# Expert weights in 22 places instead of 19, four units fetched one by one

## The diff under test

There are 22 places. Only units 12 and 13 share, with 2 and 3; all others have a place of their own (units 14 to 23 in places 12 to 21). Units 2, 3, 12, 13, 22 and 23 are fetched one by one, the others in pairs. Places 18 and 19 lie in memory that nothing uses in the first block ("tail"), and are filled right after the first six loads of the mixer's weights. Place 17 is filled behind the second row norm, 20 and 21 where 17 and 18 were. The routing's small arrays move over buffers that are not in use then, and the scratch for DMA descriptors is set to 1024 bytes.

```diff
-EXPERT_SLOTS = 19
-SHARED_FROM = 2
+EXPERT_SLOTS = 22
+SECOND_IN = {12: 2, 13: 3}
-TOGETHER = [(u, u + 1) for u in range(0, 16, 2)] + [(19, 20), (21, 22)]
-EXPERT_LOADS = sorted(TOGETHER + [(16,), (17,), (18,), (23,)])
-BLOCKS = TOGETHER + [(16, 17), (18, 23)]
+TOGETHER = [(u, u + 1) for u in range(0, 22, 2)]
+ALONE = sorted([22, 23, *SECOND_IN, *SECOND_IN.values()])
+EXPERT_LOADS = sorted([units for units in TOGETHER if units[0] not in ALONE] + [(u,) for u in ALONE])
+BLOCKS = TOGETHER + [(22, 23)]
 def slot_of(u):
-    return u if u < EXPERT_SLOTS else u - EXPERT_SLOTS + SHARED_FROM
+    return SECOND_IN[u] if u in SECOND_IN else u if u < min(SECOND_IN) else u - len(SECOND_IN)
...
     sp.wait_ge(*F.at("y_lo", 3))
-    load(16, 0)
+    fill(16)
     for unit in OUT_SPLIT:
-        load_after(unit)
+        fill_after(unit)
         if unit == "out.1.0":
-            load(18, 0)
+            fill(21)
     sp.wait_ge(*B.filled("route"))
-    load(17, 0)
+    fill(20)
+    sp.wait_ge(*F.at("n2.ss", 2))
+    fill(17)
     for units in EXPERT_LOADS:
-        if units[0] >= EXPERT_SLOTS:
+        if units[0] in SECOND_IN:
             load_when_read(0, units, 0)
...
-    total = 33684
+    total, n_tail = 33064, 4704
...
+            def fill_free():
+                for slot in (18, 19):
+                    expert_load(sp, m, experts_landed, w_experts, first_in(slot), 0)
             load_units(sp, U1, m.ring, lambda i: w_first[i],
-                       after_first=lambda: sp.dma_start(m.first_area, first).then_inc(F.sem("params"), 16))
+                       after_first={2: lambda: sp.dma_start(m.first_area, first).then_inc(F.sem("params"), 16),
+                                    SLOTS - 1: fill_free})
...
-            sp.wait_ge(M["used"], turns * LOADS + SHARED_FROM)
+            sp.wait_ge(M["used"], turns * LOADS + 2)
...
             def last_experts(i):
-                if i == SHARED_FROM:
-                    sp.wait_ge(M["used"], turns * LOADS + EXPERT_SLOTS + SLOTS - SHARED_FROM)
+                if i == min(SECOND_IN.values()):
+                    sp.wait_ge(M["used"], turns * LOADS + max(SECOND_IN) + 1)
...
-    nc = bacc.Bacc("TRN2", target_bir_lowering=False, num_devices=1)
+    nc = bacc.Bacc("TRN2", target_bir_lowering=False, num_devices=1, dynamic_dma_scratch_size=1024)
```

More of the change, by code:

```diff
@@ L506, in project_rows, with expert_load @@
                 mm.then_inc(U.parts_sem, 1)
+def expert_load(sp, m, landed, experts, u, quad):
+    block = [u in units for units in BLOCKS].index(True)
+    at = BLOCKS[block].index(u) * UNIT
+    sp.dma_start(m.expert_slots[slot_of(u)], experts[quad, block, :, at:at + UNIT]).then_inc(landed[landing(u)], 16)
 def load_units(sp, U, ring, source, ring_read=None, after_first=None, wait_too=None):
@@ L521, in load_units @@
         sp.dma_start(ring[U.slots[i]], source(i)).then_inc(U.landed_sems[U.slots[i]], 16)
-        if i == 2 and after_first is not None:
-            after_first()
+        if after_first is not None and i in after_first:
+            after_first[i]()
 def first_scalar(act, step, m, ps, B, U, F):
@@ L1279, with first_in @@
 GATE, UP, GATHER, TURN, SUM, DOWN = 0, 1, 2, 4, 5, 6
-EXPERT_SLOTS = 19
-SHARED_FROM = 2
+EXPERT_SLOTS = 22
+SECOND_IN = {12: 2, 13: 3}
 UP_UNIT, DOWN_UNIT, LOADS = KT, 2 * KT, 3 * KT
-TOGETHER = [(u, u + 1) for u in range(0, 16, 2)] + [(19, 20), (21, 22)]
-EXPERT_LOADS = sorted(TOGETHER + [(16,), (17,), (18,), (23,)])
-BLOCKS = TOGETHER + [(16, 17), (18, 23)]
+TOGETHER = [(u, u + 1) for u in range(0, 22, 2)]
+ALONE = sorted([22, 23, *SECOND_IN, *SECOND_IN.values()])
+EXPERT_LOADS = sorted([units for units in TOGETHER if units[0] not in ALONE] + [(u,) for u in ALONE])
+BLOCKS = TOGETHER + [(22, 23)]
 assert sorted(u for block in BLOCKS for u in block) == list(range(LOADS))
 def slot_of(u):
-    return u if u < EXPERT_SLOTS else u - EXPERT_SLOTS + SHARED_FROM
+    return SECOND_IN[u] if u in SECOND_IN else u if u < min(SECOND_IN) else u - len(SECOND_IN)
+def first_in(slot):
+    return [u for u in range(LOADS) if slot_of(u) == slot][0]
 def shared(u):
-    return SHARED_FROM <= slot_of(u) <= SHARED_FROM + LOADS - EXPERT_SLOTS
+    return slot_of(u) in SECOND_IN.values()
 def landing(u):
     slot = slot_of(u)
-    return slot - slot % 2 if slot < 16 else slot
+    return slot if first_in(slot) in ALONE else slot - slot % 2
 def lands(turn, u):
-    if slot_of(u) >= 16:
-        return (turn + 1) * 16
-    return (turn * 2 + (3 if u >= EXPERT_SLOTS else 2) if shared(u) else turn + 2) * 16
+    if shared(u):
+        return (turn * 2 + (2 if u in SECOND_IN else 1)) * 16
+    return (turn + (1 if u in ALONE else 2)) * 16
 def read_by(u):
-    if u >= EXPERT_SLOTS:
-        return LOADS + slot_of(u) + 1
-    return (u + EXPERT_SLOTS - SHARED_FROM if u in range(SHARED_FROM, SHARED_FROM + LOADS - EXPERT_SLOTS) else u) + 1
+    if u in SECOND_IN:
+        return LOADS + SECOND_IN[u] + 1
+    second = [v for v, slot in SECOND_IN.items() if slot == slot_of(u)]
+    return (second[0] if second else u) + 1
 def read_out(turn, units):
@@ L1496, in load @@
     def load(u, quad):
-        block = [u in units for units in BLOCKS].index(True)
-        at = BLOCKS[block].index(u) * UNIT
-        sp.dma_start(m.expert_slots[slot_of(u)], experts[quad, block, :, at:at + UNIT]).then_inc(landed[landing(u)], 16)
+        expert_load(sp, m, landed, experts, u, quad)
     def load_when_read(turn, units, quad):
@@ L1508, in load_when_read, with fill, fill_after @@
                 landed[landing(units[0])], 16)
+    def fill(*slots):
+        for slot in slots:
+            load(first_in(slot), 0)
+    def fill_after(unit):
+        sp.wait_ge(*U.given_back(unit))
+        fill(U.slot(unit))
     sp.wait_ge(*B.filled("ds1.1.1"))
     sp.wait_ge(*B.filled("ms.3"))
-    for u in (6, 7, 8):
-        load(u, 0)
+    fill(6, 7, 8)
     sp.wait_ge(*B.filled("daT.2"))
-    for u in (9, 10):
-        load(u, 0)
+    fill(9, 10)
     sp.wait_ge(*B.filled("vdtok.1"))
[L1518 to L1525, removed]
+    fill(11)
+    fill_after("z.0")
     sp.wait_ge(*F.at("d_var"))
-    load(13, 0)
+    fill(13)
     sp.wait_ge(*B.filled("hT.1"))
-    load(14, 0)
-    load_after("z.1")
+    fill(14)
+    fill_after("z.1")
     sp.wait_ge(*F.at("ym", 2))
-    load(12, 0)
+    fill(12)
     sp.wait_ge(*B.filled("ydT.1"))
-    load(15, 0)
+    fill(15)
     sp.wait_ge(*F.at("y_lo", 3))
-    load(16, 0)
+    fill(16)
     for unit in OUT_SPLIT:
-        load_after(unit)
+        fill_after(unit)
         if unit == "out.1.0":
-            load(18, 0)
+            fill(21)
     sp.wait_ge(*B.filled("route"))
-    load(17, 0)
+    fill(20)
+    sp.wait_ge(*F.at("n2.ss", 2))
+    fill(17)
     for units in EXPERT_LOADS:
-        if units[0] >= EXPERT_SLOTS:
+        if units[0] in SECOND_IN:
             load_when_read(0, units, 0)
@@ L2824, in lay_out @@
     layer, n_layer = offsets(LAYER)
-    kept = n_second + n_layer + 3 * D
-    total = 33684
+    kept = n_second
+    total, n_tail = 33064, 4704
     m.turns = sb("turns", [P, 1], I32)[:]
@@ L2831, in lay_out @@
         hT, ring, area = sb_f32("columns", KT * T), sb_f32("ring", SLOTS * UNIT), sb_f32("work", total)
+        tail = sb_f32("tail", n_tail)
     with both(F32R) as sb_f32r:
@@ L2845, in lay_out @@
     m.s = {k: m.second_area[:, o:o + w] for k, (o, w) in second.items()}
+    S = Memory(tail)
+    S.at = n_tail - n_layer - 3 * D
     m.post, m.post2 = S.take(2 * D), S.take(D)
-    early_scores = area[:, S.at - 2 * D:S.at]
+    early_scores = tail[:, S.at - 2 * D:S.at]
     m.layer_area = S.take(n_layer)
     m.lp = {k: m.layer_area[:, o:o + w] for k, (o, w) in layer.items()}
-    m.normf = m.post2
     W = Memory(area)
@@ L2861, in t2 @@
         return split(W.take(TT * n), TT)
[L2862 to L2867, removed]
+    gates_at = first["wmq"][0]
+    r.gates = split(area[:, gates_at:gates_at + TT * PASSES * EXPERTS], TT)
+    assert TT * PASSES * EXPERTS == first["wmq"][1]
+    m.normf = area[:, gates_at - D:gates_at]
+    assert gates_at - D >= first["g2"][1]
+    r.ranks = t2(PASSES * EXPERTS + QUAD)
     r.turns_i = m.turns
@@ L2872, in lay_out, with c2 @@
     m.eg, m.hid, m.hidT, m.ym = W.take(FE), W.take(FE), W.take(4 * P), W.take(D)
+    C = Memory(m.ym)
+    def c2(n):
+        return split(C.take(TT * n), TT)
+    r.lg, r.eg, r.group, r.le, r.hot1, r.hot2 = c2(36), c2(4), c2(4), c2(8), c2(8), c2(8)
+    r.by_group = C.take(TT * 32).rearrange("p (t g j) -> p t g j", t=TT, g=GROUPS)
+    r.chosen, r.rank = c2(32), c2(32)
+    r.best, r.best1, r.best2, r.nmg, r.sg, r.e2, r.w1, r.w2 = [C.take(2) for _ in range(8)]
+    r.most, r.passes, r.over = C.take(1), C.take(1), C.take(PASSES)
+    assert C.at <= D
     low_at = m_low_at
@@ L2885, in lay_out @@
     area_slots = [W.take(UNIT) for _ in range(SLOTS, 2 * SLOTS)]
-    late_slots = [area[:, W.at + i * UNIT:W.at + (i + 1) * UNIT] for i in range(5)]
```

(13 more changed lines are left out.)

## The program it belongs to

```python
h   = rmsnorm(x, norm2_g)                    # 256 x 1024
gates = route(h, w_rg, b_rg, w_re, b_re)     # few experts of 32 for each row
for e in range(32):                          # w_eg, w_eu: 1024 x 512, w_ed: 512 x 1024
    hid = silu(h @ w_eg[e]) * (h @ w_eu[e])
    x  += gates[:, e] * (hid @ w_ed[e])
x = rmsnorm(x, normf_g)
```

## Where the time went without the edit

| what | value |
|---|---|
| time, median of 3 runs | 2093.11 us |
| span of the profiled execution | 2090.9 us |
| TensorE matmul busy | 1914.2 us (92%) |
| bytes moved by DMA | 486.05 MB |
| of these read from HBM | 483.33 MB |
| loads of two units (2048 KB) | 72 |
| loads of one expert unit (1024 KB) | 48 |

### Its profile

The page is one execution under the profiler, slowest core; times in us unless marked ns, Lnnn a source line. Parts: engine busy times, 40 slices in busy tenths (PEclk is TensorE's granted clock), DMA queues, the critical chain, the costliest instruction groups (busy, mean ns, idle before and its releaser), DMA issues. The chain is left out here.

```text
span 2090.9 us, 29803 instructions
## 1 busy us (share of the span) xinstructions
PE 1914.2 (92%) x12390; PEld 1551.5 (74%) x12390; DVE 1145.8 (55%) x1581; ACT 882.4 (42%) x1286; POOL 45.0 (2%) x103
## 2 busy tenths in 40 slices
PE   8998666656689999999999999999999999999998
PEld 7983222211168887999999988888878999998887
DVE  5662111001047657468865776476664779656763
ACT  5531000000035444568643554454444677535542
POOL 0000000000010000000000000000000000000000
PEclk9999988888799999999999999999999999999999
DMA  7488999999994655533444655445545434455552
GB/s 285 156 328 342 427 427 427 427 427 426 428 394 142 238 186 180 183 140 124 169 157 149 224 196 184 163 180 204 199 170 193 162 122 152 145 178 205 184 199 81
DMA packets 56532, 486.05 MB, mean 232 GB/s; under 512 B 6272, under 2 KB 6272, under 8 KB 7392
## 3 DMA queue, kind: packets, MB, share of 16 engines
q1 hardware_dynamic: 55264, 476.24, 59.6%
q0 software_dynamic: 1152, 8.16, 1.0%
HBM read 483.33 MB, written 1.05 MB: 232 GB/s over the span
## 5 line engine op out<-in xcount | busy, mean ns | idle before, releaser
L1587 DVE TENSOR_TENSOR ring_parts<-ring,work_parts 128x2048 fp32r<-128x2048 f32 x178 | 407.4, 2291 | 204.1 <-ACT work_parts L1580 161.0
L1580 ACT ACTIVATE work_parts<-ring 128x2048 fp32r<-128x2048 f32 x128 | 244.4, 1911 | 142.1 <-PE bank L1715 80.3
L1614 PE MATMUL bank<-work_parts 128*128 128x256 f32 x1184 | 276.7, 283 | 0.8 <-DVE ring_parts L1587 0.8
L1614 PE MATMUL bank<-rows_parts,ring_parts 128*128 128x256 f32 x864 | 244.4, 283 | 0.0
L1614 PE MATMUL bank<-rows_parts,work_parts 128*128 128x256 f32 x784 | 222.5, 284 | 0.0
L1629 PE MATMUL bank<-work_parts 128*128 128x512 f32 x840 | 213.2, 393 | 0.0
L1614 PEld LDWEIGHTS bank<-work_parts 128*128 128x128 f32 x1184 | 206.6, 192 | 1.4 <-issue 1.2
L1627 PEld LDWEIGHTS bank<-work_parts,ring_parts 128*128 128x128 f32 x1280 | 174.6, 190 | 12.3
L1627 PE MATMUL bank<-work_parts,ring_parts 128*128 128x256 f32 x1280 | 178.5, 282 | 0.0
L1451 PE MATMUL bank<-work 128*32 128x512 f32 x640 | 105.1, 793 | 74.7 <-DMA work<-in_w_experts 74.7
L1629 PEld LDWEIGHTS bank<-work_parts 128*128 128x128 f32 x840 | 150.1, 189 | 26.2
(11 more groups left out here) (406 smaller groups left out, 3287.1 us busy)
## 6 DMA issues: line engine op xcount, KB each, us to landing
ring<-in_w_layers SPq DMA_DIRECT2D x242, 1024.0 KB, 4.8
ring<-in_w_experts SPq DMA_DIRECT2D x37, 2048.0 KB, 38.0
work<-in_w_experts SPq DMA_DIRECT2D x35, 2048.0 KB, 26.9
work<-in_w_experts SPq DMA_DIRECT2D x34, 1024.0 KB, 37.2
ring<-in_w_first SPq DMA_DIRECT2D x16, 1024.0 KB, 5.4
columns<-in_w_experts SPq DMA_DIRECT2D x8, 1024.0 KB, 39.2
ring<-in_w_experts SPq DMA_DIRECT2D x6, 1024.0 KB, 8.2
work<-in_post POOLq DMA_DIRECT2D x3, 1024.0 KB, 5.0
```

The lines of the kernel that those rows point to most:

```text
L1580: act.activation(his[j % len(his)], m.ring[U.slot(names[j])], ACT.Copy).then_inc(F["unit_hi"], 1)
L1587: dve.tensor_tensor(m.ring_r[slot], m.ring[slot], his[j % len(his)].bitcast(F32), ALU.subtract).then_inc(F["unit_lo"], 1)
L1614: mm = pe.matmul(out, w, x, start=k + n == 0, stop=k == KT - 1 and n == 2)
```

## Expected

The prediction took the experts to be bound by the transfer of their weights; 4.9 + 2.45 + 0.9 + 2.0 = 10.2 us saved from about 2093 us gave 2083 us, with 2079 to 2089 for 8 times in 10.

## Timing with the edit

Faster: a run takes 0.52% less time than it did.

| | before | after |
|---|---|---|
| time, median | 2092.82 us (2090.85 to 2095.2, 4 runs) | 2082.78 us (2077.97 to 2085.45, 4 runs) |
| ratio, 95% interval | | 0.9948 [0.9933, 0.9962] |
| span of the profiled execution | 2090.9 us | 2081.4 us |
| TensorE matmul busy | 1914.2 us | 1910.4 us |
| bytes moved by DMA | 486.05 MB | 486.05 MB |

A forecast was written before the change was run, and what follows sets the result against it.

The forecast's parts named there:

- The bound: Mid-experts, DMA is busy all the time at 428 GB/s while TensorE works 31.7 of 50 us, so weight transfer binds.
- 4.9 us for the two places filled in the mixer: Filling places 18 and 19 in the mixer, where DMA has idle time, takes 4.9 us out of the experts, costing the mixer nothing.
- 2.45 us for the third place at about 150 us: Filling the third new place at about 150 us, where DMA is busy only 0.30, saves another 2.45 us.
- 0.9 us, because unit 12 waits for unit 2 alone: In the experts' load queue, unit 12 waits for unit 2 alone and goes out about 0.9 us sooner.
- 2.0 us for the hole at 180 to 190 us: DMA is busy 0.80 there, 2 us lost while the queue waited for units 19 and 20; this gap should close.
- The way to slower: With nine units in flight, the queue runs dry 3 us in each of 7 turns, giving 2104 us; slower had chance 0.06.
- The sum of 10.2 us: Total saving in the experts' stretch: 4.9 + 2.45 + 0.9 + 2.0 = 10.2 us.
- the stretch ends when the last byte lands: The experts' last unit still waits for its DMA, so the stretch shortens by whatever moves into idle DMA time.
- Everything behind moves forward by as much: Behind the experts everything moves forward by the same saving, since the first layer is bound by TensorE.

## Afterwards

### Why the prediction was right

The main cause of the 10 us is this: the stretch of the experts (438.47 us before, 429.42 us after) is bound by the transfer of 201 MB of weights (192 units of 1.049 MB), and the three new places move three units out of it, into time in which DMA idled. When these three places were filled only once the experts had begun, with everything else of the change in place, the kernel took 2090.12 us instead of 2082.16, 7.96 us more. When eight places were filled then, it took 2102.61 us. The five in between cost 2.50 us each, and the prediction had 2.45 us by bytes and rate. So close a match is partly luck, as the intervals of the two medians are about 2 and 3 us wide to each side. The landing of the last unit, read in one trace of each kernel, gives 2.44 us each for the three places and 2.55 us each for the five (it lay 424.70 us behind the first expert matmul with all places filled before the experts, 432.03 us with three filled late and 444.79 us with eight).

Point by point (units 0 to 23 are the 1 MB weight loads of one turn):

- **The bound.** It was read from DMA moving 428 GB/s all the time in a 50 us window in which TensorE worked only 31.7 us. After the change the rate is 427 and TensorE works 34.51 us of the same window, so the stretch is still set by its bytes. The Trainium skill, "DMA: Bandwidth & Descriptors", section "Where 436 GB/s comes from", puts the ceiling of the path into SBUF at 435.2 GB/s; the 427 to 428 GB/s of these windows agree with that, so the rate itself had little left to give.
- **4.9 us for the two places filled in the mixer, at no cost there.** Right in size. From 0 to 50 us DMA moved 338 GB/s instead of 298, 2.0 MB more, and TensorE was as busy as it had been (39.89 and 40.01 us). The window from 20 to 30 us alone, where the share rose from 0.83 to 1.02, shows it less surely: with the two places left out of the mixer it read 0.85 in two executions and 1.01 in a third. The place in time did not matter: filled at 150 us instead of 5 us, the kernel took 2082.2 us against 2082.16. DMA had 7.1 us of idle time between 150 and 170 us in the changed kernel, and two units fit into it.
- **2.45 us for the third place at about 150 us.** In the 10 us that end with the first expert matmul DMA's rate rose from 117 to 228 GB/s, which is 1.1 MB more, one unit.
- **0.9 us, because unit 12 waits for unit 2 alone.** The first load that waits for a read place went out 3.70 us behind the first expert matmul before, and 2.84 us after it now: 0.86 us.
- **2.0 us for the hole at 180 to 190 us.** DMA's share there went from 0.80 to 1.01. This and the point above are the part that comes from the order of the queue. With the three places filled late, about this much was left: the kernel was 4.5 us faster than before by the medians, 2.1 to 5.7 us by their interval, and its stretch of the experts was 2.8 us shorter (435.71 against 438.47 us), where 2.9 us had been expected. In the two stretches concerned DMA idled 0.9 and 2.0 us less. No kernel tried the two apart, or apart from the moved routing arrays and the smaller scratch.
- **The way to slower, a queue that runs dry as unit 12 waits for unit 2 of its own turn.** It did not happen. From 200 to 550 us every 50 us window of the changed kernel moves 426 to 428 GB/s. In turn 0 TensorE did wait 0.39 us for unit 13.
- **The sum of 10.2 us, and the stretch ends when the last byte lands.** The sum was right for DMA. Before, TensorE took up the last unit as it landed, 434.79 us behind the first expert matmul (595.40 - 160.61). With the two tail places filled just before the experts TensorE again took the last unit as it landed, 424.70 us behind the first matmul (586.24 - 161.54), 10.1 us sooner. In the changed kernel TensorE came later than DMA: units 20 and 21 landed at 578.39 us and the last unit was taken up 6.19 us later, at 584.58 us, without a wait, where it was 4.97 us with the tail places filled late. So the stretch shortened by 9.05 us only. These 1.2 us of lateness come with TensorE's clock and not with the loads, which are the same in both kernels: the eight matmuls at 578.39 us took 1.94 us at a granted clock of 0.50 (the lower of its two levels, 1.2 GHz), against 1.07 us at 1.00, and with the four behind them it was 4.45 us against 2.91. The second execution of the changed kernel did the same (1.93 us at 0.50). In all three executions TensorE had waited 2.4 to 2.5 us for DMA just before; why the clock was low in only two of them is not shown.
- **"Everything behind moves forward by as much".** Nearly. In the profiled execution 1.35 us were lost again behind the experts: the first 48 matmuls of the first layer took 7.04 us at a granted clock of 0.78, where they had taken 5.59 us at 1.00. Ahead of the experts 1.8 us were gained that the change does not explain (see the last section). -1.8, -9.05 and +1.35 give the 9.5 us between the spans.

So the mechanism was right, and so was the size of what DMA gives back. Two steps missed by 1.2 and 1.35 us, both by a TensorE clock that the prediction left out, and a gain of 1.8 us ahead of the experts covered them in the one execution, by luck. The medians of all runs (10.0 us, and 12.5 us beside the other kernels) agree with the forecast, but their intervals, about 3 us to each side, are too wide to see misses of this size.

### What to carry to other kernels

Where a stretch is bound by transfer, the price of a buffer is plain: the bytes that it lets you move into idle DMA time, divided by the rate of the full queue, once for the whole stretch and not once a turn. At which point of the idle time they move did not matter here (at 5 us or at 150 us, 2082.16 and 2082.2 us), as the idle time just before the stretch held them; look for it in the windows of DMA share just ahead of the plateau, and set these windows by an event of the program and not by the clock of the trace. The order of the loads inside the plateau was worth something only where the share dropped below full, 2.8 us here. Check at the end of the stretch that the next engine still takes the last bytes as they land.

### What the runs showed of the hardware

Up to the first expert matmul all six traces run nearly the same program, yet they reach it between 156.15 and 161.54 us. Loads and the first expert matmul are told in us from the start, the other columns in us of length, except for the granted clock; the last column runs from the end of the stretch to the last instruction:

| kernel | seventh load of the mixer's weights | granted clock, 50 to 150 us | first expert matmul | stretch of the experts | first 48 matmuls of the first layer | behind the stretch |
|---|---|---|---|---|---|---|
| before | 22.63 | 0.97 | 160.61 | 438.47 | 5.59 | 1491.8 |
| changed | 23.27 | 1.00 | 158.81 | 429.42 | 7.04 | 1493.2 |
| changed, second execution | 20.85 | 1.00 | 156.15 | 429.53 | 6.96 | 1493.1 |
| tail places filled just before the experts | 22.80 | 0.95 | 161.54 | 428.38 | 7.22 | 1493.4 |
| three places filled late | 20.93 | 0.97 | 158.18 | 435.71 | 5.60 | 1492.0 |
| eight places filled late | 22.96 | 0.97 | 161.49 | 448.47 | 5.60 | 1491.7 |

Part of the shift arises before the first unit of the mixer is given back: the seventh load goes out about 2 us sooner in two of the six, one with the tail places filled in the mixer and one without. Part goes with TensorE's granted clock between 50 and 150 us:

```profile
50.00:150.00 100.00, 98.22 (x680) 88.82 (x679) 65.94 (x99) 44.61 (x82) 5.19 (x8) 0.97 0.64 243
```

```profile
50.00:150.00 100.00, 96.86 (x693) 87.32 (x692) 67.76 (x107) 45.72 (x85) 5.18 (x8) 1.00 0.66 249
```

The first row is the kernel before, the second the changed one. The clock was full in both executions with the tail places filled in the mixer and in none of the others; whether that is more than chance is not shown, and the medians (2082.16 us, and 2082.2 us with these places filled late) show no gain from it. Such shifts are as large as half the effect that is looked for. The length of the experts' stretch is steadier than the time: 429.42 and 429.53 us in two executions of the changed kernel, whose times were 2083.19 and 2080.63 us.

The first 48 matmuls of the first layer took 5.6 us at a granted clock of 1.00 in three traces, and 7.0 to 7.2 us at 0.76 to 0.78 in the other three, which are those with all three new places filled before the experts. The same three are 1.1 to 1.6 us longer behind the stretch. Before these matmuls TensorE ran the same 3.62 us of clock-keeping matmuls and then idled 2.74 us in all six. What decides it was not tried, and with one trace of most kernels the grouping may be chance.
